# Expert products split over the array by expert, expert weights in 16 KB runs, and the norm's scale moved behind the transposes, in a two-layer decoder trunk

## The chip, the cores and the metric

The kernel runs on one core of a Trainium2 chip. The metric is the device time of one execution in microseconds; a kernel's time is the median of its runs.

## The reference, cut to what matters

The trunk has 512 tokens of width 1024 and two layers. Each layer is a mixer (layer 0: a gated convolution beside a sparse attention; layer 1: a dilated attention) and then a mixture of experts (MoE). What the change touches is the MoE and the norms before it and before the mixer of layer 1:

```python
def rms_norm(x, gain):
    y = xf * lax.rsqrt(jnp.mean(xf * xf, axis=-1, keepdims=True) + NORM_EPS)
    return (y * gain).astype(x.dtype)

def hierarchical_moe(x, w_rg, b_rg, w_re, b_re, w_gate, w_up, w_down):
    p_group = softmax(xt @ w_rg + b_rg)                # 4 groups
    pg_top, g_sel = lax.top_k(p_group, 1)
    le = einsum('nd,gde->nge', xt, w_re) + b_re        # 8 experts in a group
    ...
    y = grouped_expert_ffn(xt, expert_ids, gates, ...) # top 2 experts of the group

def expert_block(args):
    h = jax.nn.silu(xb @ w_gate[e]) * (xb @ w_up[e])
    return h @ w_down[e]
# x = x + hierarchical_moe(rms_norm(x, ffn_norm), ...)
```

There are 32 experts in each layer; w_gate and w_up are 1024 x 512 and w_down is 512 x 1024, all f32, so each of the 96 weight matrices of a layer has 2 MB.

## The kernel before

**Order of the stages.** Mixer 0, MoE 0, mixer 1, MoE 1, one behind the other. Five instruction streams (TensorE "pe", VectorE "dve", ScalarE "act", GpSimd "pool", SyncE "sp") are written out by hand and meet at semaphores. The residual `x_res` stays on chip in 4 tiles of 128 tokens.

**Norms.** There are four, numbered z = 0 to 3: before mixer 0, MoE 0, mixer 1 and MoE 1. For a tile t, ScalarE squares and sums the row (L579) once `x_ready[z]` says that the tile is final; GpSimd takes the root (`root`, L462 and L463); VectorE multiplies the tile by the root (`normed_x`, L760) into `xn`; TensorE transposes the result in 8 blocks (`transpose_x`, L1120) into PSUM banks 6 and 7; VectorE copies the transposes out and multiplies by the gain (`xT_out`, L767).

**Router.** `moe(l)` on TensorE interleaves the mixer's output projection (`project_out`, its matmuls are L1130, one piece for each tile and half) with `transpose_x` and `route(t)` (L1331). VectorE adds the projection to `x_res` (L853). When all four tiles are routed it adds the bias (L920), picks the experts in a chain of small dependent operations (L926 to L940), TensorE makes each token's rank in its expert (L1349 to L1354), VectorE the one-hot slots (L953), TensorE the rows to fetch (L1451), and GpSimd issues the first gather (L538).

**Stores and loads on SyncE's queue, in order.** Weights go into a ring of nine 2 MB slots, of which slots 6 to 8 lie in `w_mix`, where the mixer's output weights stand until the projection is over. `ORDER` gives the six parts of a pair of experts: gate and up of expert 0, gate and up of expert 1, down of both. The first six parts of a layer are loaded during the mixer. Then SyncE waits for each normed tile (`xn_done`) and stores it to `xn_dram` (L380), then waits for `out_over` (the projection's end), and then loads parts 6 to 8 (L358). From there on a part is loaded when the part nine before it has been used: `parts_done` counts the used ones.

**A pair of experts** (16 pairs in a layer). The gather brings up to 64 tokens for each of two experts, 128 rows. TensorE transposes them (`transpose_rows`, L1361), VectorE applies the gain (L982). `hidden` (L1378) multiplies the 64 columns of an expert with its gate or up weights; the array holds 128 x 64 of stationary data twice, and the two halves take the left and the right 256 columns of one expert's weights, so a part is 16 matmuls of 256 columns. Each f32 matmul shows as two records in the profile, a transpose as one. ScalarE makes silu (L706), VectorE the product h (L990), TensorE transposes h (L1388), ScalarE copies it (L709), and the down products (L1440) use the two halves of the array for the two experts. The result is split in three bf16 parts (L717 to L1024) and added to the tokens' rows by one-hot products (`gated`, L1400) and VectorE (L1006). The additions of a pair run beside the next pair's products.

**Ends of a layer.** After the last pair the additions finish, `x_ready` is raised tile by tile, and the next norm or the store of the output follows. In layer 0 SyncE also loads the input weights of mixer 1 (`load_w_in1`, L422), once 90 parts are used.

## Time and profile before

| | |
|---|---|
| three runs | 1511.37, 1517.17 and 1515.55 us, median 1515.55 |
| the profiled execution | 1517.37 us, of which the span of the trace is 1515.6 |
| PE busy | 1423.9 us (94%) |
| PE weight loads (PEld) | 787.4 us |
| DVE, ACT, POOL busy | 618.3, 317.0, 152.8 us |
| moved by DMA | 446.83 MB |

Matmul ends are modelled, so a busy PE need not be PE at its peak.
### The profile page before, as it was taken

The numbers are of one execution on the slowest core, as the hardware profiler recorded it, in microseconds if no ns is written. First come the engines' busy times: TensorE is split into PE (matmuls) and PEld (weight loads), VectorE is DVE, ScalarE is ACT, GpSimd is POOL, SyncE is SP. The second block draws the span as 40 slices with busy tenths as digits, with TensorE's granted clock in tenths as the row PEclk, the third lists the DMA queues.
The fourth block names the chain that finished last, engine by engine and source line by source line (L and its number), as shares of the span: only waits on it lengthen the run. The fifth ranks groups of instructions, "written<-read, shape, count | busy, mean of one in ns | idle before, by whom it ended". The sixth has DMA issues, their size and how long they took to land.

```text
span 1515.6 us, 22217 instructions
## 1 busy us (share of the span) xinstructions
PE 1423.9 (94%) x8613; PEld 787.4 (52%) x8675; DVE 618.3 (41%) x1253; ACT 317.0 (21%) x667; POOL 152.8 (10%) x191
## 2 busy tenths in 40 slices
PE   7999999599999999998989999986999999999996
PEld 5644555355555555555445666454555555555552
DVE  3488332424334334333344466124433433433333
ACT  2120430011211211211211366000211211211210
POOL 2425200000000000000014300000000000000000
PEclk9999899699999999999999999987999999999998
DMA  8300441499999999999910250427999999999993
GB/s 314 117 37 0 172 167 42 193 398 424 426 424 425 423 427 426 424 424 427 407 35 0 88 196 2 194 96 291 411 425 422 423 427 425 424 425 425 427 424 136
DMA packets 65008, 446.83 MB, mean 295 GB/s; under 512 B 19600, under 2 KB 20656, under 8 KB 32176
## 3 DMA queue, kind: packets, MB, share of 16 engines
q1 hardware_dynamic: 60336, 437.54, 69.7%
q0 software_dynamic: 4608, 8.40, 1.5%
q8 instruction: 45, 0.74, 0.2%
q14 instruction: 19, 0.16, 0.0%
HBM read 448.01 MB, written 6.29 MB: 300 GB/s over the span
## 4 chain that ended last, share of the span: by engine, by line
PE 88%; DMA 6%; DVE 2%; issue 1%; ACT 1%; POOL 0%; SPq 0%; DVEq 0%; POOLq 0%; ACTq 0%
PE ps L1378 28%; PE ps L1130 16%; PE ps L1440 14%; PE ps L1400 9%; PE ps L1208 5%; DMA ring<-in_w_down_dram 5%; PE ps L1154 2%; PE ps L1144 2%; PE ps L1167 2%; PE ps L1361 2%; PE ps L1388 1%; PE ps L1120 1%; PE ps L1331 1%; PE ps L1178 1%; DMA buf<-xn_dram,fetch 1%
## 5 line engine op out<-in xcount | busy, mean ns | idle before, releaser
L1378 PE MATMUL ps<-ring,buf 128*64 128x256 f32 x2816 | 325.1, 384 | 0.0
L1378 PEld LDWEIGHTS ps<-ring,buf 128*64 128x64 f32 x2816 | 200.8, 138 | 126.0 <-issue 39.6
L1130 PE MATMUL ps<-w_mix,buf 128*128 128x512 f32 (+3 forms) x704 | 251.1, 516 | 0.0
L1006 DVE TENSOR_TENSOR x_res<-x_res,ps 128x512 f32<-128x512 f32 x256 | 171.8, 687 | 176.2 <-PE ps L1400 175.1
L1400 PE MATMUL ps<-buf 128*128 128x512 bf16 x706 | 178.9, 380 | 12.6 <-DVE x_res L1006 5.6
L1130 PEld LDWEIGHTS ps<-w_mix,buf 128*128 128x128 f32 x704 | 133.9, 192 | 107.2 <-issue 89.9
L1440 PE MATMUL ps<-ring,buf 128*64 128x512 f32 x704 | 158.8, 604 | 10.4 <-issue 5.2
L1378 PE MATMUL ps<-w_mix,buf 128*64 128x256 f32 x1280 | 146.6, 381 | 0.0
L1378 PEld LDWEIGHTS ps<-w_mix,buf 128*64 128x64 f32 x1280 | 91.1, 137 | 57.0 <-issue 18.2
L1400 PEld LDWEIGHTS ps<-buf 128*128 128x128 bf16 x768 | 69.8, 98 | 89.3 <-issue 26.8
L990 DVE TENSOR_TENSOR buf<-buf,ps 128x256 f32<-128x256 f32 x64 | 26.9, 421 | 207.6 <-PE ps L1378 207.6
L1020 DVE SCALAR_TENSOR_TENSOR buf<-ps,gate_now,buf 128x512 f32<-128x512 f32 x64 | 48.0, 751 | 147.3 <-ACT buf L717 147.3
L1440 PEld LDWEIGHTS ps<-ring,buf 128*64 128x64 f32 x704 | 52.6, 139 | 101.1 <-issue 99.4
L706 ACT ACTIVATE buf<-ps 128x256 f32<-128x256 f32 x64 | 24.6, 384 | 335.9 <-PE ps L1378 335.5
L717 ACT ACTIVATE buf<-ps,gate_now 128x512 bf16<-128x512 f32 x64 | 44.0, 687 | 192.6 <-PE ps L1440 192.6
L1208 PE MATMUL ps<-buf,ring 128*128 128x512 f32 x192 | 83.0, 593 | 0.0
L543 POOL COPY fetch_now<-fetch 128x1 int32 x30 | 5.4, 181 | 723.7 <-PE ps L1361 723.7
L1440 PE MATMUL ps<-w_mix,buf 128*64 128x512 f32 x320 | 70.9, 595 | 3.4 <-issue 3.4
L1024 DVE TENSOR_TENSOR buf<-buf 128x512 bf16<-128x512 f32 x64 | 44.3, 692 | 49.1 <-ACT buf L719 49.1
L709 ACT ACTIVATE buf<-ps 128x256 f32<-128x256 f32 x64 | 24.6, 385 | 188.8 <-PE ps L1388 188.8
L594 ACT ACTIVATE buf<-buf,neg_max 128x128 f32<-128x128 f32 (+3 forms) x96 | 53.1, 553 | 40.9 <-DVE neg_max L826 40.9
L1208 PEld LDWEIGHTS ps<-buf,ring 128*128 128x128 f32 x192 | 36.2, 190 | 45.2 <-issue 45.2
(150 smaller groups left out, 1173.4 us busy)
## 6 DMA issues: line engine op xcount, KB each, us to landing
ring<-in_w_gate_dram SPq DMA_DIRECT2D x44, 2048.0 KB, 26.5
ring<-in_w_up_dram SPq DMA_DIRECT2D x44, 2048.0 KB, 24.4
ring<-in_w_down_dram SPq DMA_DIRECT2D x44, 2048.0 KB, 27.2
w_mix<-in_w_gate_dram SPq DMA_DIRECT2D x20, 2048.0 KB, 24.6
w_mix<-in_w_up_dram SPq DMA_DIRECT2D x20, 2048.0 KB, 24.2
w_mix<-in_w_down_dram SPq DMA_DIRECT2D x20, 2048.0 KB, 29.0
w_mix<-in_w_out_dram SPq DMA_DIRECT2D x2, 4096.0 KB, 13.7
ring<-in_w_in_dram SPq DMA_DIRECT2D x1, 6144.0 KB, 26.5
```

The lines of the kernel that those rows point to most:

```text
L594: A.activation(prob[:, b, 0:keys], prob[:, b, 0:keys], ACT.Exp, bias=neg_max[:, b:b + 1], scale=-1.0, accum_out=denom[:, group % 2, 2 * (n ...
L717: A.activation(y_part[:, 0, cols], ps[:, 4 + hf, :], ACT.Copy, scale=gate_now[:, 0:1]).then_inc(s.y_high, 1)
L1006: V.tensor_tensor(x_res[:, t, cols], x_res[:, t, cols], ps[:, 6 + n % 2, :], ALU.add).then_inc(s.added, 1)
L1020: V.scalar_tensor_tensor(y_rest[:, cols], ps[:, 4 + hf, :], gate_now[:, 0:1], y_part[:, 0, cols], ALU.mult, ALU.subtract).then_inc(s.y_res ...
L1024: V.tensor_tensor(y_part[:, 2, cols], y_rest[:, cols], y_part[:, 1, cols], ALU.subtract).then_inc(s.y_low, 1)
L1130: last = T.matmul(out, src[:, c, cols], w[:, c, lo:hi], start=c == 0, stop=c == CHUNKS - 1)
L1144: T.matmul(ps[:, 2 * (n % 2) + u, 0:PARTS * (t + 1)], qT[rows, pair, PARTS * t:PARTS * t + PARTS], kT[rows, kv_of(2 * pair), 0:PARTS * (t ...
L1154: last = T.transpose(ps[:, 4 + u, blk], prob[:, 2 * (e % 2) + u, blk], ident)
L1208: last = T.matmul(ps[:, conv_bank(c, g), :], w_conv[:, k, lo:lo + PARTS], hT0[:, k, :], start=k == 0, stop=k == CHUNKS - 1)
L1378: last = T.matmul(ps[CAP * hf:CAP * hf + CAP, 1 + part, 0:256], x_c, w[:, c, 256 * hf:256 * hf + 256], start=c == 0, stop=c == CHUNKS - 1)
L1400: last = T.matmul(ps[:, 6 + n % 2, :], token_hot[:, t, :], y_part[:, j, 512 * hf:512 * hf + 512], start=j == 0, stop=j == 2)
L1440: last = T.matmul(ps[CAP * u:CAP * u + CAP, 4 + hf, :], h_c, w[u][:, c, 512 * hf:512 * hf + 512], start=c == 0, stop=c == 3)
```

## The change

There are four parts.

1. **Gate and up products by expert.** The two halves of the array now take the two experts of a pair, 512 columns each, instead of the two column halves of one expert. `ORDER` becomes gate, gate, up, up, down, down. silu, the product h and the copy of its transposes are done once for a pair on 128 x 512 instead of twice on 128 x 256. A slot of gate or up is released when both experts' products with that part are done.
2. **w_down in one run.** Each partition reads 16 KB in one piece instead of two pieces of 8 KB, as the gate and up weights did already.
3. **Transposes of the unscaled residual** for z = 1, 2 and 3: `transpose_x` waits for `x_ready` instead of `xn_done` and reads `x_res`. The root multiplies the logits (one VectorE operation for each tile, with the bias) and, in mixer 1, goes in as the scale of ScalarE's reads of the projections. `normed_x` is dropped for z = 2 and stays for z = 1 and 3, since the gather reads the normed rows; the last tile's comes after `xT_out` of that tile. The last piece of the projection is cut in two halves around `route(2)`, and `route` starts when the first half of a tile's features is there.
4. **Idle products.** 20, 8 and 18 f32 matmuls of 128 columns on the identity stand in TensorE's stream ahead of the rank products, ahead of the fetch products and behind them. Their results are not used.

```diff
-ORDER = ((0, 0), (0, 1), (1, 0), (1, 1), (0, 2), (1, 2))
+ORDER = ((0, 0), (1, 0), (0, 1), (1, 1), (0, 2), (1, 2))
+ROUTER_BANK = (4, 4, 5, 4)
...
-            return rows + [a[f"w_down_{l}"][e].rearrange("(h p j) n -> p h (j n)", h=2, p=PARTS)]
+            return rows + [a[f"w_down_{l}"][e].rearrange("(p c) n -> p (c n)", p=PARTS)]
...
             def norm(z):
                 for t in range(TILES):
-                    normed_x(z, t)
+                    if z == 0:
+                        normed_x(z, t)
                     xT_out(z, t)
...
-                for t in range(TILES):
+                def logits(t):
+                    dve.wait_ge(s.logits_done, t + 1)
+                    return V.scalar_tensor_tensor(logit[:, t, :], ps[:, ROUTER_BANK[t], N_ROUTER * t:N_ROUTER * (t + 1)], sumsq[:, t:t + 1], b_router[:, :], ALU.mult, ALU.add)
+                for t in range(TILES - 1):
                     project_out(l, t, 1)
                     normed_x(z, t)
-                    if t < TILES - 1:
-                        project_out(l, t + 1, 0)
+                    project_out(l, t + 1, 0)
                     xT_out(z, t)
+                project_out(l, TILES - 1, 1)
                 dve.wait_ge(s.router_in, 128)
+                logits(0)
+                logits(1)
+                xT_out(z, TILES - 1)
+                logits(2)
+                normed_x(z, TILES - 1)
+                link(logits(3))
...
-                tok = token_major[z % 2][:, :].rearrange("p (t d) -> p t d", t=TILES)
-                pe.wait_ge(N[z].xn_done, N[z].base["xn_done"] + t + 1)
+                if z == 0:
+                    tok = token_major[0][:, :].rearrange("p (t d) -> p t d", t=TILES)
+                    pe.wait_ge(N[0].xn_done, t + 1)
+                else:
+                    tok = x_res
+                    pe.wait_ge(x_ready[z], TILES if z == 2 and t else t + 1)
...
-                project_out(l, TILES - 1, 1)
+                project_out(l, TILES - 1, 1, range(CHUNKS // 2))
                 route(TILES - 2)
+                project_out(l, TILES - 1, 1, range(CHUNKS // 2, CHUNKS))
                 transpose_x(z, TILES - 1)
                 route(TILES - 1)
+                def idle_products(n):
+
+                    for _ in range(n):
+                        T.matmul(ps[:, 1, 0:PARTS], ident, ident, start=True, stop=True)
+                idle_products(20)
                 pe.wait_ge(s.picked_done, 1)
...
-                def hidden(pair, u, part, place):
-
-                    w = weights(u, part, place)
-                    for c in range(CHUNKS):
-                        if u == 0 and part == 0 and c % 4 == 0:
-                            pe.wait_ge(s.xT_done, 2 * pair + c // 4 + 1)
-                        x_c = xT[:, c, CAP * u:CAP * u + CAP]
-                        for hf in range(2):
-                            last = T.matmul(ps[CAP * hf:CAP * hf + CAP, 1 + part, 0:256], x_c, w[:, c, 256 * hf:256 * hf + 256],
+                def hidden(pair, part, g, w):
+
+                    if part == 0:
+                        pe.wait_ge(s.xT_done, 2 * pair + g + 1)
+                    for c in range(4 * g, 4 * g + 4):
+                        for u in range(2):
+                            last = T.matmul(ps[CAP * u:CAP * u + CAP, 1 + part, :], xT[:, c, CAP * u:CAP * u + CAP], w[u][:, c, :],
                                             start=c == 0, stop=c == CHUNKS - 1)
-                    last.then_inc(s.parts_done, 1)
...
+                            if c == CHUNKS - 1:
+                                last.then_inc(s.parts_done, 1)
```

## Rows read from the trace of the kernel before

**Rows 1.** The page's 40 slices of 37.9 us: granted clock in tenths, GB/s moved.
```profile
PEclk9999899699999999999999999987999999999998
GB/s 314 117 37 0 172 167 42 193 398 424 426 424 425 423 427 426 424 424 427 407 35 0 88 196 2 194 96 291 411 425 422 423 427 425 424 425 425 427 424 136
```
**Rows 2.** Chain of work, layer 0's pairs: start us, us, what.
```profile
291.84 3.51 DMA buf<-xn_dram,fetch
295.39 1.97 PE ps L1361 x8
297.38 8.75 PE ps L1378 x64
...
306.58 3.60 PE ps L1378 x32
...
344.37 7.02 PE ps L1440 x32
...
372.79 7.02 PE ps L1440 x32
...
708.83 39.12 DMA ring<-in_w_down_dram
748.04 7.11 PE ps L1440 x32
```
**Rows 3.** Issues of L358 alone, and the time from issue to landing.
```profile
L358 SPq DMA_DIRECT2D w_mix<-in_w_gate_dram x1: 477/477/477, 276.3 to 276.3; - x1
DMA to landing us min/median/max: 13.2/15.2/17.2
...
L358 SPq DMA_DIRECT2D ring<-in_w_up_dram x1: 328/328/328, 302.7 to 302.7; - x1
DMA to landing us min/median/max: 7.7/7.7/7.7
...
L358 SPq DMA_DIRECT2D ring<-in_w_gate_dram x1: 431/431/431, 323.3 to 323.3; - x1
DMA to landing us min/median/max: 9.9/12.4/14.9
```
**Rows 4.** The gather's line L538: issue to landing of all 32.
```profile
DMA to landing us min/median/max: 3.4/10.2/12.3
```
**Rows 5.** Timeline of the router's end, layer 0: start us, us, instruction, idle before.
```profile
270.97 0.69 DVE L853 TENSOR_TENSOR x_res<-x_res,ps 128x512 f32<-128x512 f32 x1 [7.64 <-PE ps L1130]
...
274.65 1.09 PE L1120 MATMUL ps<-const,buf 128*128 128x128 f32 x8 [1.62 <-DVE buf L760]
...
276.69 3.54 PE L1331 MATMUL ps<-w_router,buf 128*128 128x36 f32 x16 [0.94 <-DVE buf L767]
280.34 0.31 DVE L920 TENSOR_TENSOR buf<-ps,b_router 128x144 f32<-128x144 f32 x1 [3.71 <-PE ps L1331]
```
**Rows 6.** Chain of work, layer 1: gather, first products, last load, last products.
```profile
1032.03 4.24 DMA buf<-xn_dram,fetch
...
1449.26 40.18 DMA ring<-in_w_down_dram
...
1489.54 10.01 PE ps L1440 x32
```
**Rows 7.** Chain of work, from MoE 0 into mixer 1.
```profile
762.55 2.20 ACT buf L579 x4
...
767.95 1.64 PE ps L1120 x8
769.61 8.16 PE ps L1130 x16
...
778.65 6.87 PE ps L1130 x16
```
**Rows 8.** L422, mixer 1's first input weights: issue, and time to landing.
```profile
L422 SPq DMA_DIRECT2D w_mix<-in_w_in_dram x1: 368/368/368, 725.6 to 725.6; - x1
DMA to landing us min/median/max: 27.8/27.8/27.8
```

More of the change, by code:

```diff
@@ L276, in trunk @@
             s.base = {n: z * (2 * TILES if n[:2] == "xT" else TILES) for n in shared}
+            s.base["xn_done"] = TILES * (0, 1, 1, 2)[z]
+            s.xT_bank = [4 if z == 2 and t == 0 else 6 for t in range(TILES)]
             N.append(s)
@@ L676, in mixer1 @@
                 act.wait_ge(m.in_ps, m.base["in_ps"] + TILES + 1)
-                A.activation(v1.rearrange("p (a t) n -> p a (t n)", a=2), ps[:, 0:2, :], ACT.Copy).then_inc(m.raw_done, 1)
+                for t in range(TILES):
+                    last = A.activation(v1[:, t, :], ps[:, t // 2, N_V1 * (t % 2):N_V1 * (t % 2 + 1)], ACT.Copy, scale=sumsq[:, t:t + 1])
+                last.then_inc(m.raw_done, 1)
                 transposed_out(TILES - 1)
@@ L1180, in attention, with project_out @@
                             last.then_inc(m.spread_ps, 1)
[L1182 removed]
+            def project_out(l, t, hf, chunks=range(CHUNKS)):
                 m = M[l]
[L1184 to L1185 removed]
+                n = 2 * t + hf
+                if chunks.start == 0:
+                    if n == 0:
                         pe.wait_ge(m.w_out_in, m.base["w_out_in"] + 16)
@@ L1403, in experts @@
                 def experts(pair, place, first_of=None, next_x=True):
-                    hidden(pair, 0, 0, place)
+                    w = [weights(u, 0, place) for u in range(2)]
+                    hidden(pair, 0, 0, w)
                     if first_of is None:
                         gated(pair - 1, 0, FRONT, place.second)
-                    hidden(pair, 0, 1, place)
+                    hidden(pair, 0, 1, w)
                     if first_of is None:
@@ L1418, in experts @@
                         last.then_inc(s.gates_ps, 1)
-                    pe.wait_ge(s.silu_done, 2 * pair + 1)
-                    hidden(pair, 1, 0, place)
-                    transpose_h(pair, 0)
+                    w = [weights(u, 1, place) for u in range(2)]
+                    hidden(pair, 1, 0, w)
                     if first_of is None:
                         gated(pair - 1, 1, FRONT, place.second)
-                    hidden(pair, 1, 1, place)
+                    hidden(pair, 1, 1, w)
                     if next_x:
```

98 lines of the change are left out of this document (44 added, 54 removed).

## The prediction

> **What bounds the kernel now.** I read the 40 slices first: in both expert stages (the 9th to 20th and 29th to 39th slice) the DMA engines move 398 to 427 GB/s without a gap, in nearly all slices 422 to 427, and far less elsewhere [rows 1]. Then the chain of waits: it follows TensorE through the pairs, whose period is 28.42 us (372.79 - 344.37), but ends in a load of w_down that was issued at 708.83 and landed 39.12 us later, at 747.95; 0.1 us behind it the last down products start [rows 2]. The landings say the same. The load issued at 323.3 lands at 338.2 [rows 3], the one issued 81 loads later at 747.95 [rows 2]: 5.06 us for a load, 30.3 us for the six of a pair (the gathers' share is in it). TensorE needs 28.42 us for a pair. So TensorE lives on the nine slots filled in advance, catches up with the loads, and the end of an expert stage is set by three things alone: when the first slot is released, 87 loads at the rate of the DMA engines, and what follows the last landing. Layer 0: first release 302.7 [rows 3], last landing 747.95, so 445.2 us of stream. Layer 1 ends the same way: issue at 1449.26, landing at 1489.44 [rows 6]. Work saved on any engine in the middle of a stage is worth nothing. What counts lies at the edges: the router, the first pair, the entry into mixer 1, the last pair.
>
> **Products by expert.** A part costs 3.60 us (32 records of 256 columns) [rows 2]. The down products already have the new form, two experts side by side with 512 columns: 32 records in 7.02 us, or 3.51 for 16 [rows 2]. A pair saves 4 x 0.09 = 0.4 us, period 28.0 us, still below 30.3: worth 0 for the time, hidden by the stream. If that cover went, it would be 32 x 0.4 = 13 us. The merged silu, h and copy halve the number of small operations, hidden likewise.
>
> The price is in the release. Before, slot 0 was free after one part of the first pair: products from 297.38, release at 302.7, so 5.3 us (half of it at the lower clock) [rows 2, 3]. Now gate of both experts must be done: that is the time of two parts, 8.75 us as long as the clock is low there [rows 2], 7.1 us if it is high. So the stream starts 3.4 us later (1.8 with a high clock). Two slots then come free together, and that gives something back: before, the queue was thin at first, and the first load landed 7.7 us after its issue. I lay the new releases out with the same prices: two issues 8.9 us after the first product, the first landing 7.7 us behind, then one load in 4.95 us, two more issues long before the queue is empty, 0.6 us for a gather. The sixth load then lands 42.0 us after the first product; before it was 338.2 - 297.4 = 40.8. So of 3.4 us some 1.2 are left in layer 0. In layer 1 the first six loads lost 1 us more than in layer 0 before, and there I count 0.6. Bounds for each layer: 3.6 (nothing given back) and -1.
>
> **w_down in 16 KB runs.** Among the 174 spacings between landings from the sixth load on in both layers (first landing 338.2 [rows 3], last 1489.44 [rows 6]), those under 5.15 us, which no gather stretches, have a mean of 4.974 us for w_down (50) and 4.906 for gate and up (87). If w_down takes the latter, a layer gains 27 x 0.068 = 1.8 us. Bounds 0 and 1.8, taken at 1.8. The Trainium skill (DMA: Bandwidth & Descriptors, "Where 436 GB/s comes from") puts the ceiling of the fabric at 435.2 GB/s; the 425 of the slices is 2.4% below it, so by the page the stream could at most give 10 us a layer, by an estimate from that figure.
>
> **Transposes without the scale, before the router.** For tiles 0 to 2 this is hidden behind the projection. For the last tile, before: the add of the projection ends at 271.66, the transposes start at 274.65 since square, root and scaling come between, the first transposes are read 0.7 us later, the routing products start at 276.69 and take 3.54 us at the lower clock, the logits' add starts at 280.34, and the first gather goes out at 291.84 [rows 2, 5]. After: the last projection half ends behind route(2), 1.9 us later (the clock is high there, and the same 8 + 8 + 16 records are only reordered), so the add ends at 273.6; transposes at 273.7, routing from 275.2 with the first half, at the high clock 1.9 us, logits at 277.2. Root and normed_x of tile 3 fit in beside it. The picking chain is as long as before and starts 3.3 us earlier (I take 4 in layer 1, where the transposes too were at the lower clock); the gather is issued at 288.6.
>
> But there is a queue it is moved past. SyncE stores the normed tile and only then loads parts 6 to 8. normed_x of tile 3 now stands behind xT_out and logits(2): it ends at 276.7 instead of 274.6, so the loads move 2.1 us later, and the last of them, which landed at 276.3 + 17.2 = 293.5 [rows 3], lands at 295.6. Before, the gather was issued 1.7 us ahead of that landing and took 3.51 us [rows 2]; now it is issued 7.0 us ahead. Gathers beside loads have a median of 10.2 us and a maximum of 12.3, the free ones 3.4 [rows 4]. I take it as landing just behind the last load, at 296.0 against 295.35: +0.7 us in layer 0. In layer 1 the gather before took 4.24 us [rows 6], landing at 1036.3; the same working gives 1035.7, -0.6. Bounds: free, -3.3 and -4.1; held for 12.3 us, +5.5 and +4.0.
>
> **Idle products.** 16 routing records of 128 rows took 1.9 us at the high clock, an idle product is two such records with 128 columns, about 0.22 us: 4.5, 1.8 and 4.0 us for 20, 8 and 18. They fit in TensorE's waits for the picks (from 279 to 283 or so), for the slots and for the gather. With the gather at 296.0 the last wait still has 4.9 us uncovered behind the 18. The slice around 265 to 303 had a mean clock of 0.6 [rows 1], and the first 64 records took 8.75 us where 32 later take 3.60 [rows 2]; I expect the clock to fall again, so 0 from these, and up to 0.9 (transposes) + 1.7 (products) us a layer if it holds. If they start cold they could cost 2 us.
>
> **Into mixer 1.** Before, the squares start at 762.55, the transposes at 767.95, the projection at 769.61, and its first 16 records take 8.16 us where the next take 6.87 [rows 7]. After, the transposes need only the added tile and follow TensorE's last addition products (764.2); xT_out comes after VectorE's last add (765.0), and the projection starts at 765.8: 3.8 us, plus 1.3 for the clock that has no time to fall. Its first weights landed at 753.4 [rows 8]. The scaled copy of v in four pieces costs 0.5 at the start of the attention. Together -4.6 us. Bounds 0 and -5.1.
>
> **The last pair.** In layer 1 the last down products took 10.01 us because the clock had fallen in the wait, in layer 0 7.11 [rows 2, 6]. TensorE being 0.4 us faster waits longer in layer 0 too: up to +2.9, I take +1.
>
> **Sum.** Layer 0: 1.2 + 0.7 - 1.8 + 1 = +1.1. Mixer 1: -4.6. Layer 1: 0.6 - 0.6 - 1.8 = -1.8. Total -5.3 us on the profiled execution of 1517.4 (span 1515.6), which lies 1.8 above the median of the runs, 1515.55; taken from that median: 1510.5 us.
>
> **Rivals.** (a) *The gather is not held and the clock stays up.* Shared half and half with the loads, a gather (512 tokens twice over 16 pairs: 64 rows of 4 KB, 0.26 MB) needs 1.2 us at half of 425 GB/s and lands 4 to 5 us after its issue; TensorE then waits only 1 us uncovered. For: only 1.4 loads are queued ahead here. Against: the 10.2 us of the others. Each layer gains some 3.8 (gather) and 2.5 (clock) more: 1510.5 - 12.5 = 1498. By the Trainium skill (DMA: Bandwidth & Descriptors, "Queues, rings and completion order") each engine takes turns between queues packet by packet, which speaks for this sharing; the measured 10.2 us speaks against it as far as long queues go. (b) *The gather is held for its full 12.3 us*, in both layers at the head of the expert stage: 4.8 and 4.6 us beyond the forecast, 1520. It is slower than before as soon as the gather takes 2.6 us longer than I take it in each layer, that is over 10 us from its issue. (c) *Mixer 1 starts no sooner*, because adds or weights end later than I think: 1515. The rows speak against it. (d) *The experts' halves don't run at once*: 13 us or more; the down products speak against it.
>
> **How the numbers follow.** Chances: forecast 0.55 (its own range 1505 to 1517), (a) 0.23, (b) 0.11, (c) 0.07, (d) and others 0.04. A measurement of this kernel can tell 0.5% (7.6 us, so below 1508 or above 1523) from no change. Faster: (a) and the lower part of the forecast, 0.32. Slower: (d), others and a little of (b), 0.06. Same: 0.62. The range takes in (a) and (b): 1497 to 1520.
>
> **What would show it.** Right: first release 3 to 4 us later after the first expert product, sixth load about 41 to 42 us after it; spacing of w_down landings 4.91 us; routing of tile 3 near 1.9 us; first gather issued 3 to 4 us sooner but landing at about the same time; first projection of mixer 1 within 4 us of the last adds. Wrong: a gather that lands within 5 us (then (a)), a stream whose mean load differs from 5.06 us by more than 0.05, since 87 loads in each layer multiply it, or a DMA gap inside a stage.

## The result, and the profile after

The changed kernel takes 1519.56 us (median of 11 runs, 1515.87 to 1522.34), the kernel before beside it 1515.3 us (11 runs, 1510.18 to 1517.72): ratio 1.0033, 95% interval 1.002 to 1.0045. It is 4.3 us slower where the forecast was 5.3 us faster. It lies inside the stated range of 1497 to 1520 only at its very top, where rival (b) stood (1520); but in (b) the gather takes 12.3 us, and it took 8.0 and 9.2, so that this time matches is luck. The profiled executions differ by about as much, with spans of 1520.5 and 1515.6 us. A trace is one execution, though, and executions of one kernel lie up to 13 us apart in this record; what a single trace shows to a microsecond is read with that in mind.

The page of the kernel after, in slices of 38.0 us, beside [rows 1]:

```profile
PEclk9999899899999999999989989999999999999998
...
GB/s 312 122 32 0 171 167 42 193 381 426 427 427 427 427 427 427 427 427 428 405 16 0 54 228 1 180 58 267 427 426 427 427 428 428 427 427 428 428 427 156
```

The stream is a little faster than before (427 in place of 422 to 427), and it still is the floor of both expert stages. The chain of waits of the kernel after (start us, us, what), the lines that answer to [rows 2, 6, 7]:

```profile
288.60 8.03 DMA buf<-xn_dram,fetch
...
298.68 8.01 PE ps L1393 x32
...
373.16 7.02 PE ps L1453 x32
...
401.43 7.02 PE ps L1453 x32
...
729.67 3.65 PE ps L1393 x16
...
750.70 7.11 PE ps L1453 x32
...
770.22 2.49 issue
772.71 1.97 PE ps L1127 x8
774.70 8.96 PE ps L1137 x16
...
1034.07 9.18 DMA buf<-xn_dram,fetch
...
1496.90 7.11 PE ps L1453 x32
```

The gather takes 8.03 and 9.18 us where it took 3.51 and 4.24. The period of a pair is 28.27 us. At the entry into mixer 1 the projection starts at 774.70 in place of 769.61, behind 2.49 us of "issue", in which nothing that the profile shows holds TensorE. The last load of each layer, which answers to the landings in [rows 2, 6] (719.1 + 30.3 = 749.4 and 1495.3 us), is no longer what the last products wait for: they start 1.3 and 1.6 us behind it.

```profile
L359 SPq DMA_DIRECT2D ring<-in_w_down_dram x1: 328/328/328, 719.1 to 719.1; - x1
DMA to landing us min/median/max: 30.3/30.3/30.3
```

Where the difference arises, after minus before along the path, in us: last landing of layer 0 +1.5; last down products +2.7; last addition product +5.05; projection +5.1; its 17th record +5.9; first weight load of layer 1 +5.4; last landing of layer 1 +5.8; end +4.9. (That first load goes out during the mixer of layer 1, at 884.1.) So layer 0 loses 2.7, the entry 2.7 more, and layer 1 wins 0.5. The forecast had +1.1, -4.6 and -1.8: along this path the entry missed by 7.3 us, the layers by 1.6 and 1.3. The 0.5 won in layer 1 hangs on one row: the last down products of before took 10.01 us at the lower clock [rows 6], and in e10, which has the same products, 7.1 us:

```profile
1488.65 7.11 PE ps L1440 x32
```

Between the last down products and mixer 1, two views of both kernels. First TensorE's share of the windows in the kernel after (from:to, us, PE busy, PEclk, DMA share, GB/s):

```profile
757.00:761.40 4.40, 2.19 (x10) 1.00 0.91 325
761.40:770.40 9.00, 6.77 (x17) 0.62 0.11 31
```

And the kernel before (PE, PEld, DVE, ACT and POOL busy, then PEclk, DMA share, GB/s):

```profile
758.40:765.00 6.60, 4.57 (x18) 1.41 (x18) 5.36 (x8) 2.45 (x5) 0.93 (x3) 1.00 0.50 163
```

The granted clock, at its upper level before while the last sums were added, fell to its lower one (0.62 is a mean of both) in the changed kernel, behind a wait of TensorE of 3.06 us where it had been 2.71. The length of that wait doesn't explain it: e7 below waits 3.07 us there and keeps the upper level. From the start of the last down products to the end of the last addition product it is 18.5 us, before 16.1. The timeline of the kernel after then shows the gap (start us, us, instruction, idle before):

```profile
772.71 1.54 PE L1127 MATMUL ps<-const,x_res 128*128 128x128 f32 x6 [3.48 <-issue]
```

In the kernel before the same gap is there, and I had not read it as one:

```profile
765.72 0.75 DVE L760 TENSOR_SCALAR buf<-x_res,sumsq 128x1024 f32<-128x1024 f32 x1 [0.74 <-POOL sumsq L463]
...
767.95 1.64 PE L1120 MATMUL ps<-const,buf 128*128 128x128 f32 x8 [3.77 <-issue]
```

The scaling of tile 0 (L760) was over at 766.47 there, 1.5 us ahead of these transposes. So the norm was not what they waited for last.

### The profile page after: what moved, and what is told of

Read it like the earlier page. It is cut to its first block, busy times and chain, and to the rows that moved or that the text cites. A ratio compares the mean times of both kernels' runs of the same rounds, so it can differ in the third digit from the quotient of the medians.

```text
span 1520.5 us, 18302 instructions
## 1 busy us (share of the span) xinstructions
PE 1439.3 (95%) x6749; PEld 649.9 (43%) x6811; DVE 609.1 (40%) x1223; ACT 310.5 (20%) x606; POOL 152.1 (10%) x191
## 4 chain that ended last, share of the span: by engine, by line
PE 81%; DMA 14%; DVE 2%; issue 1%; ACT 1%; SPq 0%; DVEq 0%; POOLq 0%; ACTq 0%
PE ps L1393 25%; PE ps L1137 16%; PE ps L1453 12%; PE ps L1414 9%; DMA ring<-in_w_gate_dram 6%; PE ps L1218 5%; PE ps L1161 2%; PE ps L1174 2%; PE ps L1151 2%; DMA ring<-in_w_up_dram 2%; DMA w_mix<-in_w_gate_dram 2%; DMA w_mix<-in_w_up_dram 2%; PE ps L1378 2%; DMA buf<-xn_dram,fetch 1%; PE ps L1127 1%
## 5 line engine op out<-in xcount | busy, mean ns | idle before, releaser
L1393 PE MATMUL ps<-ring,buf 128*64 128x512 f32 x1408 | 395.1, 601 | 13.5 <-DMA ring<-in_w_gate_dram 10.4
L1393 PE MATMUL ps<-w_mix,buf 128*64 128x512 f32 x640 | 218.6, 597 | 4.1 <-DMA w_mix<-in_w_gate_dram 3.6
L1393 PEld LDWEIGHTS ps<-ring,buf 128*64 128x64 f32 x1408 | 116.1, 138 | 207.0 <-issue 206.8
L1414 PE MATMUL ps<-buf 128*128 128x512 bf16 x706 | 183.2, 387 | 12.4 <-DVE x_res L1010 5.5
L1453 PE MATMUL ps<-ring,buf 128*64 128x512 f32 x704 | 155.9, 595 | 0.9 <-ACT buf L709 0.7
L1393 PEld LDWEIGHTS ps<-w_mix,buf 128*64 128x64 f32 x640 | 62.9, 136 | 91.4 <-issue 89.1
L709 ACT ACTIVATE buf<-ps 128x512 f32<-128x512 f32 x32 | 19.1, 597 | 352.0 <-PE ps L1402 352.0
L1453 PEld LDWEIGHTS ps<-ring,buf 128*64 128x64 f32 x704 | 50.2, 137 | 90.8 <-issue 88.6
L1453 PE MATMUL ps<-w_mix,buf 128*64 128x512 f32 x320 | 70.9, 595 | 0.0
L994 DVE TENSOR_TENSOR rope<-rope,ps 128x512 f32<-128x512 f32 x32 | 22.0, 688 | 118.5 <-PE ps L1393 118.5
L707 ACT ACTIVATE rope<-ps 128x512 f32<-128x512 f32 x32 | 19.1, 597 | 213.0 <-PE ps L1393 213.0
```

Of the source, the lines that this page charges most:

```text
L1393: last = T.matmul(ps[CAP * u:CAP * u + CAP, 1 + part, :], xT[:, c, CAP * u:CAP * u + CAP], w[u][:, c, :], start=c == 0, stop=c == CHUNKS - 1)
L1414: last = T.matmul(ps[:, 6 + n % 2, :], token_hot[:, t, :], y_part[:, j, 512 * hf:512 * hf + 512], start=j == 0, stop=j == 2)
L1453: last = T.matmul(ps[CAP * u:CAP * u + CAP, 4 + hf, :], hT[:, c, CAP * u:CAP * u + CAP], w[u][:, c, 512 * hf:512 * hf + 512], start=c == 0 ...
```

## The experiments

All times are medians, beside runs of the kernel before on the same chip: 1514.41 us for the first four, 1514.73 for the next four, 1514.53 for the next four, 1516.03 for the last. The third column is a run's median less that of before beside it, and differences between runs below are taken between these (the kernel after: +4.3).

| run | us | to before, us | ratio to before, 95% interval |
|---|---|---|---|
| e1, parts 1 and 2 alone | 1519.28 | +4.9 | 1.0037 (1.0024 to 1.005) |
| e2, parts 3 and 4 alone | 1516.68 | +2.3 | 1.0013 (0.9999 to 1.0028) |
| e3, after without code of further passes | 1512.5 | -1.9 | 0.999 (0.9981 to 0.9999) |
| e4, before without it | 1511.78 | -2.6 | 0.9987 (0.9973 to 1.0002) |
| e5, after with marks | 1521.92, one run | +7.2 | |
| e6, after without idle products | 1521.21 | +6.5 | 1.004 (1.0026 to 1.0053) |
| e7, after, third load behind the gather | 1507.44 | -7.3 | 0.9948 (0.9929 to 0.9968) |
| e8, before with parts 3 and 4 and both repairs | 1501.75 | -13.0 | 0.9917 (0.9896 to 0.9938) |
| e9, after, branch taken early | 1514.87 | +0.3 | 0.9994 (0.998 to 1.0008) |
| e10, before, branch taken early | 1513.38 | -1.2 | 0.9985 (0.9971 to 0.9999) |
| e11, after with both repairs | 1503.87 | -10.7 | 0.9921 (0.9897 to 0.9946) |
| e12, after with w_down in 8 KB runs | 1524.74 | +10.2 | 1.0053 (1.0034 to 1.0071) |
| e13, e8 with w_down in 16 KB runs | 1507.95 | -8.1 | 0.9948 (0.9929 to 0.9968) |

**e1 and e2, the change in two halves.** e1 is the kernel before with products by expert and 16 KB runs; e2 is the kernel before with the norms, the router and the idle products.

```diff
 # e1
-ORDER = ((0, 0), (0, 1), (1, 0), (1, 1), (0, 2), (1, 2))
+ORDER = ((0, 0), (1, 0), (0, 1), (1, 1), (0, 2), (1, 2))
...
 # e2
-tok = token_major[z % 2][:, :].rearrange("p (t d) -> p t d", t=TILES)
+tok = x_res
```

> Parts 1 and 2 of the change alone (products by expert, release of slots two at a time, w_down in 16 KB runs), on the kernel before. Theory: a pair can start only when the second expert's gate weights have landed, so the last down products start about 1.3 us behind the last landing (before: 0.1 us behind), in both layers; the first release comes 3.4 us later after the first product, of which the sixth landing keeps 1 to 2 us. Expected +1 to +4 us on the whole, all of it at the two ends of the expert stages. Rival (all of the loss is the router's and the entry's into mixer 1): 0 or below, since the stream's loads are 0.07 us shorter for w_down.

> Parts 3 and 4 alone (transposes of the unscaled residual, last normed tile later, idle products), with the products, the slots' release and the two runs of w_down as before. Theory: the gather is issued 3.3 us sooner and lands at 296 to 297 in layer 0 (before: 295.35), since the last slot load lands 2 to 3 us later; the first release then comes about 1 us later than before (5.3 us after the first product); the entry into mixer 1 gains nothing (3.5 us between the last addition product and the first transpose, as before). Expected +1 to +2 us. Rival (the clock that fell beside the last additions, not the branch, is what cost the entry): the entry is 2 to 4 us sooner than before and the whole below the time of before.

Measured: +4.9 us for the products alone, above the 1 to 4 expected, and +2.3 for the router alone; together the change has +4.3, so the two don't add up exactly (intervals of about 2 us either way). The products thus cost more than they bring, and the router, which was to bring the gain, brings none. Both halves miss the prediction: its terms give -0.8 for parts 1 and 2 (1.2 + 0.6 - 3.6 + 1) and -4.5 for parts 3 and 4 (0.7 - 0.6 - 4.6). Of e1's +4.9 the traces show little: its profiled execution has a span of 1516.3 us, 0.7 more than before's, so where the rest lies stays open. In e2's trace the transposes start only at 771.80, 3.48 us behind TensorE's last addition product and 2.7 us behind VectorE's last add (over at 769.1), though they need nothing but the added tile. What stands between them was left to find.

**e3 and e4, without the code for further passes.** In both, TensorE's stream leaves out the load of the largest count, the branch and the code of the passes that only run when an expert has more than 64 tokens. So these two kernels are right only for data like this case's.

```diff
-most = pe.value_load(max_count[0:1, 0:1], min_val=0, max_val=TOKENS)
-with pe.If(most > CAP):
-    with pe.Fori(1, LEVELS) as b:
-        with pe.If(most > b * CAP):
-            steps(b)
```

> The changed kernel with TensorE's code for further passes left out (the read of the largest count, the branch over it and the block itself); that block isn't executed with this data, so all that the kernel computes here stays. Theory: the 3.48 us between the last addition product and the first transpose of mixer 1 are TensorE getting past the branch and fetching the code behind it; without it they become under 1 us and the kernel gains about 3 us (1516.5). Rival (it is the wait for x_ready or the engine's clock): the gap stays at 3 to 3.5 us and the time at 1519.6.

> The kernel before with the same code left out of TensorE's stream (not executed with this data). Theory: there the norm hid most of the branch; the transposes start when the scaled tile is written (about 766.5 instead of 767.95), a gain of 1.4 us. Rival: no difference.

Measured: 6.2 us off the kernel after, twice the 3 expected, and 2.6 us off the kernel before, where 1.4 was expected. TensorE's timeline of e3: the transposes stand at the last addition products, without a gap.

```profile
760.18 6.05 PE L1414 MATMUL ps<-buf 128*128 128x512 bf16 x18 [3.06 <-DVE x_res L1010]
766.07 1.04 PE L1127 MATMUL ps<-const,x_res 128*128 128x128 f32 x8
```

The transposes also took 1.04 us instead of 1.97, at the upper clock: the gap had cost twice, once by itself and once by the clock that fell in it.

**e5, marks around the branch.** Single idle products as marks.

```diff
+idle_products(1)
 pe.wait_ge(s.count_done, 1)
+idle_products(1)
 most = pe.value_load(max_count[0:1, 0:1], min_val=0, max_val=TOKENS)
+idle_products(1)
 with pe.If(most > CAP):
...
+idle_products(1)
```

> The kernel after with four single idle products (128 columns, into a bank that is free there) as marks behind the last addition products of a layer: ahead of the wait for the count, ahead of the load of the count into a register, ahead of the branch over the further passes, and behind it. In the kernel after, TensorE's last addition product ends at 769.23 and the first transpose of the residual starts at 772.71: 3.48 us without any record. Theory (the gap is the step over the code of further passes): the first three marks stand within 1.5 us of each other, right behind the last addition product, and over 2 us lie between the third and the fourth. Rival 1 (the load of the count into a register): most of the gap lies between the second and the third. Rival 2 (a wait for the count or for the residual): between the first and the second, or between the fourth mark and the transposes. Whole time within 2 us of the kernel after.

TensorE's timeline of e5 (a mark is two records):

```profile
764.55 4.54 PE L1414 MATMUL ps<-buf 128*128 128x512 bf16 x14
768.94 0.83 PE L1361 MATMUL ps<-const 128*128 128x128 f32 x6
772.88 0.61 PE L1361 MATMUL ps<-const 128*128 128x128 f32 x2 [3.11 <-issue]
773.28 1.91 PE L1127 MATMUL ps<-const,x_res 128*128 128x128 f32 x8
```

Three marks stand together, so neither the wait for the count nor the issue of its load costs anything; 3.11 us lie between the third and the fourth, at the branch. The view of the DMA queues shows what happens there. First the gap of the kernel after, 769.2 to 772.7, then e3 from 764 to 769, around its transposes, where there is no such branch (queue: packets, MB, share):

```profile
q8 instruction: 1, 0.02, 1.9%
q14 instruction: 1, 0.01, 0.6%
```

```profile
q14 instruction: 1, 0.01, 0.7%
```

A packet of 0.02 MB of instructions on queue 8 moves in the gaps of before, after and e5, and none around e3's transposes. In e9 below, which passes the branch earlier, such a packet moves at the same place as the branch, in TensorE's wait between 758.0 and 761.0. So the reading is that TensorE jumps over the code and waits for the instructions behind it. The place of the cost, the branch, is shown by e3, e5, e9 and e10; that it is the instructions that are waited for, and not the loaded count that the branch compares, is argued from these packets, which also move at other times (one in before at 768.63, beside the transposes). The Trainium skill (Runtime: NRT & Kernel Launch, "Instruction fetch mechanics") says that a taken branch whose target lies outside of what is already fetched must load that page first, and names it an instruction-fetch stall; the traces agree with it, with 3.1 to 4.0 us for one.

**e9 and e10, the branch taken early.** The last addition products (24 of them; the expectations say 32) go into both arms, so that the branch is passed while TensorE would wait for VectorE's last sum anyway.

```diff
 with pe.If(most > CAP):
+    last_gated(0)
     with pe.Fori(1, LEVELS) as b:
         with pe.If(most > b * CAP):
             steps(b)
+with pe.If(most <= CAP):
+    last_gated(0)
```

> The kernel after, with the last 32 addition products of a layer placed inside both arms of the branch over the further passes: TensorE takes the branch while it waits for VectorE's last sum, and nothing else is changed. In the kernel after, these products start at 762.25, end at 769.23, and the transposes follow at 772.71. Theory (the step over that code, some 3.5 us, was all that kept my forecast of the entry from coming true; it hides in the 3 us of waiting ahead of the products): transposes within 0.5 us of the last addition product, projection of mixer 1 about 4 us sooner, and in layer 1 nothing, since no transposes follow there: 1514 to 1516 beside 1519.6 of the kernel after, ratio 0.999 to 1.001. Rival 1 (leaving the code out took 7 us off the kernel after, so the branch costs once in each layer, or the clock of the additions is bound up with it): 1511 to 1513. Rival 2 (only the place of the gap moves, additions start later): 1518 or more.

> The kernel before with the same move of its last 32 addition products into both arms of the branch. In the kernel before, these products end at 764.18, the transposes start at 767.95 and the projection at 769.61, but there the transposes also need the square, the root and the scaling of tile 0, which ends at 766.47. Theory: the transposes start right behind the scaling, at 766.5 or so, and the branch is worth 1.5 us here: 1512.5 to 1514 beside 1514.7, ratio 0.9985 to 1. Rival 1 (the scaling is late by itself, nothing is gained): 1514.5 to 1515.5. Rival 2 (the gap is the larger part in this kernel too, as the 2.6 us say that leaving the code out gave): 1511.5 to 1512.5.

TensorE in e9:

```profile
760.96 7.61 PE L1414 MATMUL ps<-buf 128*128 128x512 bf16 x24 [2.95 <-issue]
768.40 1.04 PE L1127 MATMUL ps<-const,x_res 128*128 128x128 f32 x8
770.93 7.10 PE L1137 MATMUL ps<-w_mix,buf 128*128 128x512 f32 x16 [1.50 <-DVE buf L767]
```

The theory holds in both. In e9 the gap is gone, 4.0 us are won, and the additions are over 17.65 us after the start of the last down products, where it was 18.5 in the kernel after: the branch is hidden, in the wait for VectorE. In e10, where the transposes also need the scaling, 1.2 us are won: they start at 769.65, 0.05 us behind the scaling instead of 1.5. For the place of the gap nothing is left open. That the clock falls beside the additions in some kernels and not in others was not explained: from the first to the last of the products behind the wait its mean is 0.57 in after, 0.72 to 0.78 in e1, e2, e3, e5, e6, e8, e9, e10 and e12, and 1.00 in before, e4, e7, e11 and e13, and waits of 2.7 and 3.1 us stand on both sides.

**e6, without idle products.**

```diff
-idle_products(20)
...
-    idle_products(8)
...
-    idle_products(18)
```

> The kernel after without its three groups of idle products (20, 8, 18). My forecast put them at 0, because the granted clock falls all the same; the trace shows 0.50 at 278 to 280 and again from about 294 to 300.7 in layer 0, but 1.00 through layer 1's router up to about 1041. Theory (they are worth nothing in layer 0, and little in layer 1): 1519 to 1523, ratio to the kernel before 1.002 to 1.006; in layer 1 the routing products of tile 3 and its transposes run at 0.50 again and take some 3.5 us in place of 1.9. Rival 1 (they cost time ahead of the slots or the gather): 1516 to 1518, since TensorE reaches its next real work sooner. Rival 2 (they hold the clock where it matters): above 1524.

Measured 1521.21, 2.2 us above the kernel after, within what two such medians can differ by: worth little or nothing, as forecast.

**e7, the gather ahead of the third load.**

```diff
 for q, (u, j) in enumerate(ORDER[:SLOTS - IN_RING]):
+    if q == 2:
+        sp.wait_ge(s.xg_in, 16)
     load(l, IN_RING + q, 2 + u, j)
```

> The kernel after, with the third of the loads of parts 6 to 8 waiting until the first gather has landed; in the kernel after it is issued about 9.5 us ahead of the gather. In the kernel after the first gather is issued at 288.60, lands at 296.63, and the last of the three loads lands at 296.5. Theory (the gather is held by the loads queued ahead of it, each of which is 2 MB that the 16 engines move in 4.9 us): with one load fewer ahead it lands 3.5 to 4.5 us after its issue, at 292.3 to 293; the first pair and the first release come 3.5 to 4 us sooner, the DMA engines stand idle for up to 1 us around the gather and the load of the slot left over lands inside the stream; less by 4 to 6 us in all for both layers: 1513.5 to 1515.5, ratio 0.999 to 1.0005. Rival 1 (the gather's 8 us are its own, from its 256 rows): it lands 8 us after its issue as now, and the late load adds up to 4.9 us a layer: 1525 or more. Rival 2 (only the stream's bytes count from the first issue, and a load moved from ahead of the gather to behind it is merely shifted): no gain, 1518 to 1521, since the sixth landing comes 4.9 us later in the queue and eats what the release wins.

The chain of e7, and TensorE's timeline of it at the entry, where the gap of the branch is the longest of all (3.96 us):

```profile
289.93 3.92 DMA buf<-xn_dram,fetch
...
1028.50 4.54 DMA buf<-xn_dram,fetch
```

```profile
758.01 1.47 PE L1416 MATMUL ps<-buf 128*128 128x512 bf16 x6 [3.07 <-DVE x_res L1012]
...
766.91 1.97 PE L1129 MATMUL ps<-const,x_res 128*128 128x128 f32 x8 [3.96 <-issue]
```

11.6 us off the kernel after, twice what I expected. The gather (128 rows, not the 256 of the expectation) gives 4.1 and 4.6 us itself. Windows of the kernel after show the rest (from last landing to first release, then e7 from the gather's landing to its first release):

```profile
296.60:306.70 10.10, 10.00 (x42) 4.33 (x43) 1.38 (x2) 0.00 (x0) 1.20 (x2) 0.80 0.09 24
```

```profile
293.80:302.60 8.80, 8.27 (x42) 3.70 (x43) 1.29 (x2) 0.00 (x0) 1.21 (x2) 1.00 0.72 266
```

In the kernel after the DMA engines stand nearly idle for 10 us, because all nine slots are full and TensorE has only begun. The load moved behind the gather fills that hole and costs nothing: from first release to last landing it is 442.4 and 441.4 us in e7, 442.7 and 441.5 in the kernel after. Besides, the shorter wait for the gather leaves the clock up (1.00 against 0.80), so the first two parts take 7.09 us instead of 8.01.

Six gathers, those of both layers in after, e2 and e9, were issued 7.8 to 9.7 us ahead of the landing of the third load and landed 0.1 to 0.7 us behind it: in the kernel after at 296.6 and 1043.3, the loads at 296.5 and 1042.6. In e7 the gather was issued 3.3 and 2.0 us ahead of the last landing (293.2 in layer 0) and took 3.9 and 4.5 us.

It looks as if the gather had to wait until the loads are through, but it doesn't. The queue views of the kernel after, from the gather's issue to 293.1 us, and from there to 295 (q1 carries the loads, q0 the gather):

```profile
q1 hardware_dynamic: 134, 1.93, 100.4%
```

```profile
q1 hardware_dynamic: 36, 0.57, 70.4%
q0 software_dynamic: 47, 0.16, 21.1%
```

For 4.5 us none of its packets moves, then they move beside those of the third load. And in the middle of a layer a gather overtakes loads: in the kernel before, one issued at 544.5 landed at 555.1, and a load issued 3.5 us ahead of it at 570.5.

```profile
L538 POOL DMA_INDIRECT buf<-xn_dram,fetch_now x1: 1235/1235/1235, 544.5 to 544.5; - x1
DMA to landing us min/median/max: 10.6/10.6/10.6
...
L358 SPq DMA_DIRECT2D w_mix<-in_w_gate_dram x1: 346/346/346, 541.0 to 541.0; - x1
DMA to landing us min/median/max: 29.5/29.5/29.5
```

By the Trainium skill (DMA: Bandwidth & Descriptors, "Queues, rings and completion order") an engine takes turns between queues packet by packet, and the traces agree as far as they can show it: the gather's packets get in between those of loads that were queued ahead. The middle times from issue to landing, 10.2 us before [rows 4] and 10.8 after, say the same, though the loads queued ahead of them took over 20 us each. What comes late is the first packet. In all fifteen traces it moves 4.1 to 4.6 us after the issue when two or more loads are under way, and 1.6 to 2.0 us when none is or the last one lands within 4 us of the issue, as in before and e7. Why is not shown.

**e8, the best version found.** The kernel before with parts 3 and 4 of the change, e7's wait and e10's branch; products and runs as before.

```diff
 # the router's and the norms' part of the change, and
+    if q == 2:
+        sp.wait_ge(s.xg_in, 16)
...
+with pe.If(most <= CAP):
+    last_gated(0)
```

> The kernel before with the change's router, transposes of the unscaled residual and loads of parts 6 to 8 ordered behind the gather as in the run above (third one), its products of the experts left as they were before (first release after one part), and the last 32 addition products of a layer placed inside both arms of the branch over the further passes, so that TensorE takes the branch ahead of them, while it waits for the last sum of VectorE. Theory (the step over the code costs some 3.5 us behind the last addition products, and hides in the wait of 2.7 to 3.1 us ahead of them): the transposes start within 0.5 us of the last addition product, the entry into mixer 1 is 3 us sooner than before; first release at 298 to 299 in place of 302.7; together 1503 to 1508, ratio 0.992 to 0.996. Rival 1 (what costs is any branch, wherever it stands): the gap is still there, or the additions start 3 us later: 1509 to 1512. Rival 2 (the load behind the gather arrives too late for the third pair's stream): stream from first release to last landing longer by 4 to 5 us a layer, 1511 to 1515.

Measured 1501.75, 13 us faster than before and a little below the 1503 to 1508 expected. Chain and TensorE's timeline of e8, of an execution of 1495.89 us, its fastest:

```profile
284.62 4.33 DMA buf<-xn_dram,fetch
...
1017.81 4.49 DMA buf<-xn_dram,fetch
...
1432.68 39.20 DMA ring<-in_w_down_dram
1471.97 7.11 PE ps L1468 x32
```

```profile
750.63 7.64 PE L1428 MATMUL ps<-buf 128*128 128x512 bf16 x24 [3.01 <-DVE buf L1038]
...
758.11 1.04 PE L1138 MATMUL ps<-const,x_res 128*128 128x128 f32 x8
```

The first release is at 296.0 in this execution (302.7 before [rows 3]), and the transposes follow the additions at once.

**e11, both repairs on the change.**

```diff
+    if q == 2:
+        sp.wait_ge(s.xg_in, 16)
...
+with pe.If(most <= CAP):
+    last_gated(0)
```

> The kernel after with both repairs: the third load of parts 6 to 8 behind the first gather, and the last addition products inside both arms of the branch. Alone, the first took 12 us off the kernel after (1507.4 beside 1519.6). Theory (the two act at different places and add up, with some 4 to 5 us from the branch): 1502 to 1504. Rival 1 (the products split by expert, with their later first release and 16 KB runs, are as good as the old products once the gather is early: then this kernel equals the one with the old products and both repairs, 1501.75): 1500 to 1502. Rival 2 (the new products cost 4 us and more, as the kernel with them alone showed beside before, 1519.3 against 1514.4): 1505 to 1508.

1503.87 us: the repairs add up (11.6 + 4.0 = 15.6, measured 15.0). Beside e8 it says what the new products are worth once nothing else is in the way: 2.3 us slower, with intervals of 3 to 4 us either way, so not distinguishable from nothing. Rival 2, 4 us and more, is not excluded by these intervals.

**e12, w_down in 8 KB runs again.**

```diff
-return rows + [a[f"w_down_{l}"][e].rearrange("(p c) n -> p (c n)", p=PARTS)]
+return rows + [a[f"w_down_{l}"][e].rearrange("(h p j) n -> p h (j n)", h=2, p=PARTS)]
...
-h.rearrange("s (p c) -> s c p", c=4)[:, c, :]
+h.rearrange("s (h p j) -> s h j p", h=2, j=2)[:, c // 2, c % 2, :]
```

> The kernel after with w_down loaded in 8 KB runs again (two per partition, as in the kernel before) and the transposes of h reading the matching hidden units; all else as after. My forecast gave the 16 KB runs 1.8 us a layer. Theory (a load in 8 KB runs takes 0.07 us longer, 27 such loads lie in a layer's stream): the undisturbed spacing of w_down landings is 4.97 us again in place of 4.90, first release to last landing 444.5 in layer 0 and 443.3 in layer 1 in place of 442.7 and 441.5, whole time 1522 to 1524, 3 to 4 us above the kernel after. Rival (the spacing is set by the 2 MB alone, and the stream of the kernel after is shorter only because its slots come free in twos): spacing 4.90, stream and whole time as in the kernel after, 1519 to 1520.5.

Measured 1524.74, 5.9 us above the kernel after by the medians, 3.0 by the ratios (1.0053 and 1.0033), and the intervals touch. Spacing between landings under 5.15 us, worked out from the issues and landings: w_down 4.97 (48 of them), gate and up 4.91; in the kernel after both are 4.90 to 4.91. From first release to last landing 444.9 and 443.7 us, in place of 442.7 and 441.5. So in the traces the 16 KB runs give 2.2 us a layer; the forecast had 1.8.

**e13, 16 KB runs with the old products.** e8 with one thing more.

```diff
-return rows + [a[f"w_down_{l}"][e].rearrange("(h p j) n -> p h (j n)", h=2, p=PARTS)]
+return rows + [a[f"w_down_{l}"][e].rearrange("(p c) n -> p (c n)", p=PARTS)]
...
-x_c, w[:, c, 256 * hf:256 * hf + 256]
+x_c, w[:, c, :].rearrange("k (p q j) -> k q p j", q=2, j=2)[:, hf]
```

> The kernel of the run with the repaired router and branch and with the products of the experts as they were before (first release after one part; measured 1501.75), with one thing of the change's product part added: w_down in 16 KB runs. To match, each half of the hidden units takes the columns 4p, 4p + 1 or 4p + 2, 4p + 3 of gate and up, so those products read their 256 columns in steps. Theory (16 KB runs are worth 0.07 us for each of 27 loads a layer and come free of the later release): w_down's undisturbed spacing 4.91 in place of 4.965, stream from first release to last landing 442 to 442.7 in place of 444.5, 1497 to 1499. Rival 1 (the shorter stream of the kernels with 16 KB runs comes from slots freed in twos, not from the runs): spacing 4.91 but stream 444 and more, 1501 to 1503. Rival 2 (products that read in steps take longer than 3.67 us a part; from 4.15 us on TensorE's pair outlasts the 30.3 us of the stream): 1505 and more.

The spacing (4.93) and the stream are near those of the theory and the time is that of rival 2, though its threshold of 4.15 us a part is far off. The stream is shorter, 442.5 and 441.6 us beside 444.5 and 444.3 in e8, yet the kernel is 4.9 us slower than e8 (the two traces differ by more, as e8's is of its fastest execution and e13's of its slowest). Its chain at the end of layer 0 and of layer 1:

```profile
744.29 3.78 PE ps L1404 x32
749.81 7.07 PE ps L1466 x32
...
1484.50 7.07 PE ps L1466 x32
```

The last loads land at 742.8 and 1476.6, and the last down products start 7.0 and 7.9 us behind them: here TensorE never caught up. The chain at the second and third pair of e8, then of e13, gives the periods:

```profile
337.63 7.02 PE ps L1468 x32
...
366.05 7.02 PE ps L1468 x32
```

```profile
343.19 7.02 PE ps L1466 x32
...
372.30 7.02 PE ps L1466 x32
```

A part whose columns are read in steps takes 3.78 us instead of 3.60, a pair 29.11 instead of 28.42. The point from which TensorE decides isn't the 30.3 us of the stream, as I had written, since it begins nine parts behind and has to catch up. In e8, 337.63 + 14 x 28.42 = 735.5, and the last load lands at 740.5: a margin of 5 us in a whole layer, 0.36 us a pair. In e13, 343.19 + 14 x 29.11 = 750.7, and the load lands at 742.8.

## Why the prediction was wrong

**Failed: "Into mixer 1".** "After, the transposes need only the added tile and follow TensorE's last addition products (764.2)" is the step that failed. I counted the norm as what TensorE waits for, though the transposes [rows 7] stand 1.5 us behind the end of the scaling; the jump over the code stood there hidden behind the norm, and when the norm went, the jump was next. Forecast -3.8 to the start of the projection, measured +2.4 (and +2.7 up to layer 1's first load, where the forecast had -4.6). Of these 6.2 us some 3.1 are the jump: the projection starts 5.5 us behind TensorE's last addition product in the kernel after and 2.4 in e9. 0.8 are the copy: even in e9 the projection starts 1.6 us behind VectorE's last add and not the 0.8 that I had taken. 2.4 are added ahead of the jump, 2.0 by the clock beside the last additions (6.98 us for products that took 4.94) and 0.4 of "issue" on VectorE ahead of them; the forecast had nothing for either, and why the clock fell is open. Rival (c), the entry no sooner, was what happened; I had given it 0.07 because "the rows speak against it".

**Parts 1 and 2 as a whole: missed.** My terms for them add up to -0.8, and e1 measured +4.9. The two paragraphs below account for some of it, the rest is open.

**"The last pair": its number right in layer 0 by luck, missed in layer 1.** I took +1 from the clock. Measured is +1.2 in layer 0, but the down products ran at the upper clock (7.11 us as before), and the reason is another: two gate loads must now be in before the pair begins. The second one lands at 729.5 (the pair starts at 729.67, before at 725.33), and TensorE needs 21.0 us from there to the last down products, the four loads behind it only 19.9. In layer 1 the same costs 1.5 us, which my sum lacks, and the down products are faster (7.11 us, not 10.01), which it lacks too and which may belong to that one execution of before, as e10 shows.

**"Products by expert": the layout of the releases right, the saving too large.** The first slots are released 8.0 us after the first product, which I had laid out at 8.9 (two parts, a good deal of them at the low clock). The sixth landing is 41.7 us behind that product; forecast 42.0. The saving of 0.4 us a pair was 0.15: a period of 28.27 us, not 28.0. That it brings nothing held as far as e11 beside e8 can tell, but the cover is thinner than I wrote: not the 1.9 us between 28.42 and 30.3 for each pair but some 0.4 with the old products, as e8 and e13 show.

**"w_down in 16 KB runs": right.** Forecast 1.8 a layer, e12's traces show 2.2. (My 174 spacings are those of all 87 loads of a layer; from the landing at 338.2 on there are 162, with the same means. And 1515.55 - 5.3 is 1510.25, not 1510.5.)

**"Transposes without the scale", and the queue: right in layer 0 in its times.** The gather was forecast for 288.6 and went out at 288.60; it was to land at 296.0, landed at 296.63, 0.1 us behind the last of the three loads; so +1.3 us against before, where I had +0.7. Layer 1 was mis-sized: -0.6 forecast; the gather landed 7.0 us later than before where the layer itself had begun 5.4 later, so +1.6. The queue starts 2.8 us later against the layer's own beginning, not 2.1, and the three loads beside a gather take 1.4 us longer. That "the measured 10.2 us speaks against it", the sharing, was a wrong reading: gathers with 10.2 us overtake loads that were queued ahead, so they do share, and it is their first packet that comes 2.5 us later. Rival (a), a gather that lands in 4 to 5 us, didn't happen by itself, but e7 reached its numbers by holding back a load: 11.6 us, for which I had worked out 12.5.

**"Idle products": right.** 0 forecast, e6 shows nothing that two medians can tell. They held the clock through layer 1's router (1.00 up to 1041, before 0.50), and it fell afterwards all the same in the wait for the gather.

## What to carry to other kernels

Before you count on a wait that goes, look whether the instruction starts right behind what you think releases it: a microsecond or more between the two, labelled "issue", is the next bound and will take the place of the first. Put a branch over code that doesn't run where its engine waits anyway; here that was worth 4.0 us. Issue a small transfer that others wait for before the large loads are piled up on the DMA engines, and put off the loads that fall in a hole of the DMA engines: here one added wait gave 11.6 us.

## What was not expected of the hardware

- A branch of TensorE over code that isn't run cost 3.1 to 4.0 us in each of eight traces (before, after, e1, e2, e5, e6, e7, e12), and a packet of instructions moved in it.
- A gather of 128 rows issued 7.8 to 9.7 us ahead of the last landing of three loads of 2 MB took 7.9 to 9.9 us (after, e2, e9; in e3, e5, e6 and e12, with three loads too, 6.7 to 9.4); issued 0.9 to 3.9 us ahead of the last landing it took 3.5 to 4.6 us, with three loads (before, e1, e4, e10) as with two (e7, e8, e11, e13).
- A gather's first packet moved 1.6 to 2.0 us after its issue when little or nothing was under way, and 4.1 to 4.6 us after it with two or more loads of 2 MB under way (434 gathers in fifteen traces); 408 of these 434 landed ahead of a load issued before them.
- f32 products that read their 256 columns in steps of two took 3.78 us for 32 records, those that read them in one piece 3.60: 5% more.
- Undisturbed loads of 2 MB came 4.97 us apart with 8 KB runs and 4.90 to 4.91 with 16 KB runs, in all kernels but e13 (w_down 4.93).
